# First weight products, gates and mix of a two-block network, rearranged

### Which function is being tuned?

```python
def rmsnorm(x, g):
    y = x * lax.rsqrt(jnp.mean(x * x, axis=-1, keepdims=True) + EPS)
    return y * g
...
def swiglu(u, w_gate, w_up, w_down):
    return (jax.nn.silu(u @ w_gate) * (u @ w_up)) @ w_down
# first step: h = swiglu(rms_norm(x, norm_pre[0, 0]), ffn1_gate[0], ...)
...
# second block, u = rmsnorm(x, norm_mix)
y_ssm = mamba2_branch(...) @ w_ssm_out            # 2048 -> 1024
y_att = dilated_attention_branch(q, k, v) @ w_att_out   # 512 -> 1024
# the three patterns of attention are joined by a softmax over their log sums
gates = jax.nn.sigmoid(gate_logits + b_gate)      # 2048 columns
mixed = gates[0] * y_ssm + gates[1] * y_att
x = x + mixed @ w_mix_out
```

### Which lines change?

At the start: the first norm row is fetched once (4 KB) and spread over the partitions by two products with a row of ones; the first two units land, and are rounded, in halves; TensorE runs six products whose result is not used; VectorE makes the low part of the first unit in place of GpSimd; ScalarE squares each half of x in one instruction and takes the second root before it rounds the second unit; the first products are ordered by halves. In the second block: the gate units and the mix units take the form of `rows_unit` (now `by_rows`, which can wait for the low weights after its first eight matmuls), with an addition of the two halves of the bank by ScalarE and VectorE; the softmax over the patterns keeps its sums in PSUM and uses reductions; the weighing of the second head's probabilities goes from VectorE to ScalarE; the mixing is done in PSUM in place, and one weight rounding is put between the halves of the mixed result. `sel`, `run` and `run_ssm` grow to 128 partitions.

```diff
+        gate_pair = (1, 4)
+        log_sum = bank[0][:, 384:396].rearrange("p (a b) -> p a b", a=2)
+        top = bank[0][:, 396:400].rearrange("p (a b) -> p a b", a=2)
+        total = bank[0][:, 400:404].rearrange("p (a b) -> p a b", a=2)
+        norm = bank[0][:, 404:416].rearrange("p (a b) -> p a b", a=2)
...
             sp.dma_start(x[:, 0, :], a["x"][:, 0, :]).then_inc(sems["x_in0"], 16)
-            sp.dma_start(raw[0][:], a["w"][0]).then_inc(sems["raw_landed0"], 16)
             sp.dma_start(cst[:, 0:P], a["cst"][:, 0:P]).then_inc(sems["ident_in"], 16)
-            sp.dma_start(raw[1][:], a["w"][1]).then_inc(sems["raw_landed1"], 16)
-            sp.dma_start(x[:, 1, :], a["x"][:, 1, :]).then_inc(sems["x_in1"], 16)
+            for n in range(2):
+                for half in range(2):
+                    k = slice(half * UNIT // 2, (half + 1) * UNIT // 2)
+                    sp.dma_start(raw[n][:, k], a["w"][n][:, k]).then_inc(sems[f"raw_{('first', 'landed')[half]}{n}"], 16)
+                if n == 0:
+                    sp.dma_start(x[:, 1, :], a["x"][:, 1, :]).then_inc(sems["x_in1"], 16)
...
             for n in range(N_UNITS):
                 pool.wait_ge(sems["w_hi"], p.count("w_hi"))
+                if n == 0:
+                    continue
...
+                    if r == 0:
+                        act.dma_start(rows[0:1, 0, :], a["rows"][0:1, :]).then_inc(sems["row_landed0"], 16)
...
+                act.wait_ge(sems[f"x_in{t}"], 16)
+                fn(junk, x[:, t, :], AF.Square, accum_out=st[:, 48 + t:49 + t])
+                root(st[:, 54 + t:55 + t], st[:, 48 + t:49 + t], D).then_inc(sems["rms_pre"], 1)
+
+            def first_split(n):
+
+                for half in range(2):
+                    k = slice(half * UNIT // 2, (half + 1) * UNIT // 2)
+                    name = f"raw_{('first', 'landed')[half]}{n}"
+                    act.wait_ge(sems[name], p.count(name, 16))
+                    fn(whi[n][:, k], raw[n][:, k], AF.Copy).then_inc(sems[("w_hi_half", "w_hi")[half]], 1)
+                state["split"] += 1
...
-                    split()
+                    first_split(0)
                     u_hi(0)
-                    split()
                     first_root(1)
+                    first_split(1)
...
+                b = gate_pair[j % 2]
                 act.wait_ge(sems["unit_done"], p.value("unit_done", u + 1))
+                fn(sw2[0], halves(b, 1), AF.Copy).then_inc(sems["gate_low"], 1)
+                split_to(u + 1)
+                act.wait_ge(sems["gate_sum"], p.count("gate_sum"))
                 for q in range(2):
                     i = 2 * j + q
-                    r = fn(gates[:, i, :], bank[gate_bank[j % 4]][:, q * SEQ:(q + 1) * SEQ], AF.Sigmoid,
-                           bias=small[:, Z_BG + i:Z_BG + i + 1])
+                    r = fn(gates[:, i, :], bank[b + q][:, 0:SEQ], AF.Sigmoid, bias=small[:, Z_BG + i:Z_BG + i + 1])
                 r.then_inc(sems["gates_out"], 1)
-                split_to(u + 1)
...
+            def weigh_probs():
+
+                act.wait_ge(sems["att_norm"], p.count("att_norm"))
+                for g in range(3):
+                    for t in range(NT):
+                        c = 36 + 2 * g + t
+                        r = fn(Pb[1][:, g, seen(t)], Pb[1][:, g, seen(t)], AF.Identity, scale=gat[:, 1, c:c + 1])
+                    r.then_inc(sems["act_prob"], 1)
...
-            split_to(b2 + 55)
+            for c in range(4):
+                u = b2 + 46 + 2 * c
+                split_to(u + 1)
+                act.wait_ge(sems["unit_done"], p.value("unit_done", u + 2))
+                fn(sw2[c % 2], halves(4 + 2 * (c % 2), 1), AF.Copy).then_inc(sems["mix_low"], 1)
+                split_to(u + 2)
             for n in range(4):
+                if n % 2 == 0:
+                    split_to(b2 + 55 + n // 2)
                 act.wait_ge(sems["mixed"], p.count("mixed"))
-                fn(uT[0][:, 2 * n:2 * n + 2, :], mixed[:, 2 * n:2 * n + 2, :], AF.Copy).then_inc(sems["hi_part"], 1)
+                fn(uT[0][:, 2 * n:2 * n + 2, :], half2(4 + n), AF.Copy).then_inc(sems["hi_part"], 1)
...
+            def first_scale(t):
+
+                r = st[:, 54 + t:55 + t]
+                dve.wait_ge(sems["rms_pre"], p.count("rms_pre"))
+                dve.reciprocal(r, r)
+                dve.drain()
+                for h in range(2):
+                    c = slice(h * 512, (h + 1) * 512)
+                    stt(ub[:, t, c], bank[2 + h][:, :], r, x[:, t, c], ALU.mult, ALU.mult).then_inc(sems["u_ready"], 1)
+
+            def first_lo(half):
+
+                dve.wait_ge(sems[("w_hi_half", "w_hi")[half]], 1)
+                for c in range(half * UNIT // 2, (half + 1) * UNIT // 2, UNIT // 4):
+                    k = slice(c, c + UNIT // 4)
+                    r = tt(wlo[0][:, k], raw[0][:, k], whi[0][:, k].bitcast(F32), ALU.subtract)
+                r.then_inc(sems["first_lo"], 1)
...
+            def gate_sum(j):
+                dve.wait_ge(sems["gate_low"], p.count("gate_low"))
+                o = halves(gate_pair[j % 2], 0)
+                tt(o, o, sw2[0], ALU.add).then_inc(sems["gate_sum"], 1)
...
-                dve.wait_ge(sems["unit_done"], p.value("unit_done", b2 + 46 + 2 * c + 2))
+                dve.wait_ge(sems["mix_low"], p.count("mix_low"))
+                o = halves(4 + 2 * (c % 2), 0)
+                tt(o, o, sw2[c % 2], ALU.add)
+                dve.drain()
...
                 dve.wait_ge(sems["unit_done"], p.value("unit_done", b2 + 54 + half + 1))
-                for n in (2 * half, 2 * half + 1):
+                pair = (2 * half, 2 * half + 1)
+                for n in pair:
+                    tt(half2(4 + n), half2(4 + n), gates[:, 8 + 2 * n:10 + 2 * n, :], ALU.mult)
+                for n in pair:
                     dve.drain()
-                    tt(mixt, half2(n), gates[:, 8 + 2 * n:10 + 2 * n, :], ALU.mult).then_inc(sems[f"dve_read{n}"], 1)
-                    dve.drain()
-                    tt(mixed[:, 2 * n:2 * n + 2, :], mixed[:, 2 * n:2 * n + 2, :], mixt, ALU.add).then_inc(sems["mixed"], 1)
-                dve.drain()
-                for n in (2 * half, 2 * half + 1):
+                    tt(half2(4 + n), half2(4 + n), mixed[:, 2 * n:2 * n + 2, :], ALU.add).then_inc(sems["mixed"], 1)
+                for n in pair:
                     dve.wait_ge(sems["hi_part"], p.count("hi_part"))
                     k = slice(2 * n, 2 * n + 2)
-                    tt(uT[1][:, k, :], mixed[:, k, :], uT[0][:, k, :].bitcast(F32), ALU.subtract).then_inc(sems["mixed_lo"], 1)
+                    tt(uT[1][:, k, :], half2(4 + n), uT[0][:, k, :].bitcast(F32), ALU.subtract).then_inc(sems["mixed_lo"], 1)
...
+            def by_rows(b, w, j, parts, start=True, stop=True, low_waited=True):
+
+                both = bank[b].rearrange("p (a b) -> p a b", a=2)
+                tiles = [slice(k * 256 + j * P, k * 256 + (j + 1) * P) for k in range(KT)]
+                for k, c in enumerate(tiles):
+                    pe.matmul(both, w[0][:, c], parts[:, :, k, :], start=start and k == 0, stop=False)
+                if not low_waited:
+                    pe.wait_ge(sems["w_lo"], p.count("w_lo"))
+                for k, c in enumerate(tiles):
+                    r = pe.matmul(both[:, 0], w[1][:, c], parts[:, 0, k, :], start=False, stop=stop and k == KT - 1)
+                return r
+
+            def rows_unit(b0):
+
+                n = state["unit"]
+                state["unit"] += 1
+                w = whi[n % RING], wlo[n % LAND]
+                pe.wait_ge(sems["w_hi"], n + 1)
+                for j in range(2):
+                    r = by_rows(b0 + j, w, j, uT_parts, low_waited=j == 1)
+                r.then_inc(sems["unit_done"], 1)
...
+            def part_phase(w, part, b, t, half, ks):
+
+                for k in ks:
+                    pe.matmul(bank[b][:, :], uT[0][:, 4 * half + k, t * P:(t + 1) * P], w[part][:, k * 512:(k + 1) * 512],
+                              start=part == 0 and half == 0 and k == 0, stop=False)
...
+                    pe.wait_ge(sems["ident_in"], 16)
                     u_transposes(0)
                     wa, wb = (whi[0], wlo[0]), (whi[1], wlo[1])
                     state["unit"] = 2
+                    pe.wait_ge(sems["u_hi"], p.count("u_hi"))
+                    pe.wait_ge(sems["w_hi_half"], 1)
+                    part_phase(wa, 0, a, 0, 0, (0, 1))
                     pe.wait_ge(sems["w_hi"], 1)
-                    hi_phase(wa, a, 0, 0, True)
+                    part_phase(wa, 0, a, 0, 0, (2, 3))
+                    pe.wait_ge(sems["first_lo"], 1)
+                    part_phase(wa, 1, a, 0, 0, (0, 1))
                     lo_phase(wa, a, 0, 0, True)
+                    pe.wait_ge(sems["u_hi"], p.count("u_hi"))
+                    pe.wait_ge(sems["w_hi_half"], 2)
+                    part_phase(wb, 0, a, 0, 1, (0, 1))
```

(83 more changed lines are left out.)

70 lines of the change are left out of this document (31 added, 39 removed).

### What did one profiled run look like?

How to read it: one execution, slowest core, us unless ns; L and a number is a source line. 1 busy time by engine, 2 the same in 40 slices (tenths; PEclk the granted TensorE clock), 3 DMA queues, 4 the chain that set the end, 5 groups by cost and what they waited for, 6 DMA issues and landing times.

```text
span 1946.8 us, 29409 instructions
## 1 busy us (share of the span) xinstructions
PE 1918.5 (99%) x11818; PEld 1710.1 (88%) x11818; DVE 740.0 (38%) x1416; ACT 1086.4 (56%) x1446; POOL 1556.3 (80%) x1231
## 2 busy tenths in 40 slices
PE   7999999999999999999999999999999999999998
PEld 6888899988888888889999888888998999988887
DVE  2221767521311222138573231113666864032112
ACT  6645684456644565456744665446666665445443
POOL 7998786666899799979676759997677787878995
PEclk9999999999999999999999999999999999999999
DMA  8554533143655565545323535555343344445552
GB/s 327 178 201 173 201 146 130 48 178 123 221 191 194 189 225 189 191 182 185 130 88 110 193 134 204 185 191 217 135 149 146 138 151 149 175 162 215 192 185 100
DMA packets 48520, 332.10 MB, mean 171 GB/s; under 512 B 5376, under 2 KB 6272, under 8 KB 10112
## 3 DMA queue, kind: packets, MB, share of 16 engines
q1 hardware_dynamic: 43920, 314.61, 44.4%
q10 hardware_dynamic: 4464, 15.61, 2.3%
HBM read 329.15 MB, written 1.05 MB: 170 GB/s over the span
## 4 chain that ended last, share of the span: by engine, by line
PE 88%; DVE 5%; ACT 4%; ACTq 1%; DVEq 1%; issue 1%; POOL 1%; DMA 0%
PE bank L2042 17%; PE bank L1814 16%; PE bank L1815 16%; PE bank L1816 16%; PE bank L2044 9%; ACT arena L407 2%; PE bank L2250 1%; PE bank L2266 1%; PE bank L1931 1%; PE bank L1949 1%; PE bank L1933 1%; PE bank L1897 1%; ACT whi L407 1%; PE bank L2511 1%; ACTq L451 1%
## 5 line engine op out<-in xcount | busy, mean ns | idle before, releaser
L380 POOL TENSOR_TENSOR wlo<-raw,whi 128x512 fp32r<-128x512 f32 x1188 | 1513.3, 1311 | 334.8 <-ACT whi L407 334.5
L407 ACT ACTIVATE whi<-raw 128x2048 fp32r<-128x2048 f32 x297 | 567.2, 1912 | 187.7 <-PE bank L1816 178.0
L407 ACT ACTIVATE arena<-bank 128x512 f32<-128x512 f32 (+4 forms) x377 | 203.6, 549 | 420.1 <-PE bank L2044 234.8
L2042 PE MATMUL bank<-uT,whi 128*128 128x512 f32 x1440 | 360.0, 392 | 1.2 <-POOL wlo L380 1.2
L2042 PEld LDWEIGHTS bank<-uT,whi 128*128 128x128 f32 x1440 | 261.7, 189 | 50.4 <-POOL wlo L380 1.6
L1814 PE MATMUL bank<-uT,whi 128*128 128x256 f32 x960 | 277.8, 289 | 0.0
L1815 PE MATMUL bank<-uT,whi 128*128 128x256 f32 x960 | 271.5, 283 | 0.0
L1816 PE MATMUL bank<-uT,wlo 128*128 128x256 f32 x960 | 271.4, 283 | 0.0
L2044 PEld LDWEIGHTS bank<-uT,wlo 128*128 128x128 f32 x1440 | 196.4, 190 | 14.1
L2044 PE MATMUL bank<-uT,wlo 128*128 128x256 f32 x1440 | 200.8, 282 | 0.0
L1814 PEld LDWEIGHTS bank<-uT,whi 128*128 128x128 f32 x960 | 183.9, 192 | 3.3 <-issue 2.1
(11 more groups left out here) (299 smaller groups left out, 2747.8 us busy)
## 6 DMA issues: line engine op xcount, KB each, us to landing
raw<-in_w SPq DMA_DIRECT2D x297, 1024.0 KB, 4.8
rows<-in_rows ACTq DMA_DIRECT2D x23, 512.0 KB, 4.7
arena<-in_mem ACTq DMA_DIRECT2D x2, 1024.0 KB, 7.1
x<-in_x SPq DMA_DIRECT2D x2, 512.0 KB, 7.2
out<-x SPq DMA_DIRECT2D x2, 512.0 KB, 2.7
arena<-in_amask ACTq DMA_DIRECT2D x1, 576.0 KB, 6.8
cst<-in_cst SPq DMA_DIRECT2D x1, 468.0 KB, 12.5
arena<-in_lvl SPq DMA_DIRECT2D x1, 384.0 KB, 13.5
```

The lines of the kernel that those rows point to most:

```text
L380: r = pool.tensor_tensor(wlo[n % LAND][:, k], raw[n % LAND][:, k], whi[n % RING][:, k].bitcast(F32), ALU.subtract)
L407: return act.activation(o, i, f, **k)
L2042: pe.matmul(both, w[0][:, c], uT_parts[:, :, k, :], start=k == 0, stop=False)
```

### How long did it take before?

| | before |
|---|---|
| median time, us (3 runs, 1946.99 to 1948.67) | 1948.38 |
| time of the profiled execution, us | 1948.59 |
| its span, us | 1946.8 |
| TensorE busy, us (share of the span) | 1918.5 (99%) |
| GpSimd busy, us (share) | 1556.3 (80%) |
| ScalarE busy, us (share) | 1086.4 (56%) |
| VectorE busy, us (share) | 740.0 (38%) |
| first TensorE instruction begins, us | 8.76 |
| first product of the third unit begins, us | 27.10 |

### What was expected?

TensorE, busy 99% of the span, was taken as the bound; 4 + 2.9 + 2.2 + 1.3 gave 10.4 us, less a little for a rougher start. Forecast 1938.5 us, range 1935 to 1943.5 us.

### Did it help?

New time over old: 0.9954, so close to no change.

| | before | after |
|---|---|---|
| median time, us | 1947.02 (5 runs, 1946.98 to 1948.67) | 1937.78 (5 runs, 1937.00 to 1940.43) |
| ratio, with 95% interval | | 0.9954 (0.9941 to 0.9968) |
| profiled execution: time, span, us | 1948.59, 1946.8 | 1937.37, 1935.6 |
| TensorE busy, us | 1918.5 | 1915.9 |
| first product of the third unit begins, us | 27.10 | 23.92 (timeline), 24.08 (chain) |

The medians differ by 9.2 us.

The account below looks back on a forecast made before the run.

Parts of the forecast that it names:

- 4 us at the start: Start: GpSimd loses one unit, about 5 us; third unit's first product begins at 23 us, not 27.10, saving 4 us.
- wider products: Second block, eight gate and eight mix units: 5.58 us by rows against 5.76 us in 256-column matmuls, saving 2.9 us.
- taken as free of cost and of gain: Start: the six idle products lie in time that TensorE spent waiting; no saving was put on them.
- wait of 2.2 us in the first pair of heads: First pair's attention: wait for VectorE's low part goes, since VectorE loses six scalings ahead of it; saves 2.2 us.
- wait of 1.3 us at the end of the mixing: Last mixing unit: wait for low weights goes, since its rounding now comes between the halves; saves 1.3 us.
- hand-overs of banks: Gate and mix units: twelve waits of 1.2 us would cost 14 us, giving 1952.5 us; chance of slower 0.02.
- fit in the 5.6 us of a unit: Gate and mix units: added copies and additions, about 1.3 us a unit, fit beside ScalarE's and VectorE's work.

### Why was the prediction right in its time and wrong in parts?

The time of 1937.8 us and the direction were forecast well (1938.5 us). Four gains were forecast: 4 us at the start, 2.9 us by the wider products, and 2.2 and 1.3 us by two waits that would go. In the traces they came out at 3.3, 2.7, 2.5 and 1.9 us. The first two are less than forecast, the first and third came in part or wholly by another way, and the largest part of the result was not among them.

In what follows, a unit is one of the 297 blocks of 1 MB of weights, the high and low weights are its two parts, and a lead is the time by which the changed kernel has used a unit sooner than the kernel before, in the two profiled executions. At the end this lead is 11.2 us, where the medians differ by 9.2 us.

**The main cause, with 4.9 of these 11.2 us, is the growth of the 48 products that spread running sums from 64 or 40 rows to 128.** With these rows alone put back the kernel took 1943.06 us, 5.3 us more than the change, and its trace lost 4.9 us just there. TensorE works with 128-row products on both sides of them. A pair of the narrower ones took 0.43 us in the chain of waits in place of 0.29 us, and the eight products behind the first pair 1.03 us in place of 0.84 us. The four pairs of a group of heads came to 1.07 us in three of the four groups, and to 0.12 us in the third. The prediction passed over this line of the diff: it does more arithmetic on zeros, and the printed duration of one product (276 against 280 ns) shows no gain. The Trainium skill, page "TensorEngine Tiling (Array Packing)", section "Key Properties", says that changing the tiling mode, as against the tile, drains TensorE. By that rule the short products would pay at each passage; the traces agree in kind, with 0.14 us on the pair and 0.19 us behind it.

**The start was put at 4 us; in the profiled execution it was 3.3 us, and relieving GpSimd had little part in it.** The prediction took one unit off GpSimd's queue so that the third unit's low weights come sooner. But in the kernel before GpSimd sat idle for 0.83 us until ScalarE had rounded that unit. And with the whole start put back, GpSimd's queue as long as before, the low weights of the third unit were there at 28.1 us, and TensorE first used them at 28.55 us. An estimate for the new start says the same: had GpSimd made that unit's low part too, its three times 5.0 us from 10.1 us on would have ended at 25.2 us, and TensorE first used the third unit's low weights at 25.7 us. The wait of 1.2 us for GpSimd went because TensorE now starts the third unit on its high weights. That is worth 1.5 us, the same in all seven traces that have it. The sum was also mis-sized: the third unit began at 24 and not at 23 us, because the first weight product came no sooner than before (10.63 against 10.85 us). It waits for the landing of the first unit's second half, at 9.0 us here and up to 9.9 us in other executions with this start. The other 1.8 us of the lead are partly luck. Until TensorE's granted clock rises, its 512-column products begin 0.43 us apart, and 0.23 us afterwards, and it rose at 12.45 us here and at 13.35 us in before. Estimated from seven traces at equal clock and landing, the rearranged start is worth 1.1 us, about what went of the waits for VectorE's scaling of the second half of x (0.34 and 1.02 us before, 0.25 us after). About 0.6 us are luck. With the whole start put back the kernel took 1939.4 us, 1.6 us more.

**The six products whose result is not used were taken as free of cost and of gain; this stays open.** Without them the kernel took 1939.83 us, 2.0 us more. But in its trace the clock rose at 14.21 us, among the 9.9 to 16.5 us of five executions with them, and with its own clock and landing taken into account its first two units took as long as theirs.

**The wider products were put at 2.9 us and gave 2.7.** The eight gate units gained 1.34 us and the eight mix units 1.38 us (0.16 us of it hidden under a wait, told below), 0.17 us a unit, since they had TensorE as their limit. With narrow products there, the traces moved apart by 2.5 us.

**The wait of 2.2 us in the first pair of heads went, by 2.5 us, but not because six scalings left VectorE.** With all twelve scalings put back on VectorE the gain of 2.46 us was still there. What removed it, by the timelines, is the shorter way to the maxima: the sign was moved into the exponential, and six operations of 128 by 2 numbers went that had taken 1.25 to 3.8 us each on VectorE beside GpSimd's subtractions (0.17 us later, while GpSimd ran nothing). VectorE reaches its scalings 4.9 us sooner after its first read of the scores, and 4.7 us of that lie in this stretch. No run put the six operations alone back. The Trainium skill, page "SBUF — State Buffer", section "SBUF: two separate sides", describes such waits: VectorE, when its instruction is in a mode that uses two ports or has two inputs in SBUF, and GpSimd share a pair of ports, and the one that starts first holds it for its whole instruction. The 1.28 us of one such operation against 0.17 us, and GpSimd's 1.31 us for one subtraction, agree with that. The scalings matter later: put back, they delay the gates' sums, and the kernel took 1941.22 us.

**The wait of 1.3 us at the end of the mixing went, with 1.9 us gained there.** The weights' rounding is now done between the halves of the mixed result, and VectorE's additions and subtractions there, now in PSUM, take 0.7 us each in place of 0.9 and 1.2 us. No run takes these two apart.

**The hand-overs of banks, named as the way to slower, cost once and not twelve times.** The last gate unit shares its banks with the first mix unit, and TensorE waited 1.5 us for its sigmoids. With the two pairs of banks in the opposite order that wait was gone, the trace gained 1.7 us there, and the kernel took 1936.36 us. The other hand-overs fit in the 5.6 us of a unit, as forecast: every gate unit gains its 0.17 us.

**Small losses that stay partly open.** In the first block 0.85 us was given back over its two layers, most of it a few units behind the delta-rule part's last spread products (with the old row counts there, 0.36 us a layer). At the start of the state-space part 1.2 and 0.35 us were given back. The 1.2 us are a wait of 1.0 us of TensorE for VectorE that before doesn't have. They were 0 in one execution, that of the kernel with the gate banks in the opposite order; there ScalarE's copy of a weight unit waited 3.46 us for its landing and not 4.03 us, and stood less in the way of its next table load. That it hangs on the landing is argued from this, not shown by a run of its own.

The sum by the traces: 1.8 (start) + 1.5 (high weights first) + 4.9 (128 rows) + 2.5 (attention) + 2.7 (forms) - 1.7 (hand-over) + 1.9 (end of the mixing) - 2.4 (given back) = 11.2 us, the difference of the two spans. So the total was near by luck in part: a missed gain of 4.9 us met 4.1 us of missed losses.

### What carries over to other kernels?

Where TensorE bounds a kernel, read its cost from the spacing along the chain of waits, not from printed durations. Here products of fewer rows between full ones cost time in themselves and in the products behind them, and padding their operands with zeros to 128 rows removed that. Before an operation is moved to another engine to end a wait, look at what stands ahead of it: six changes of sign, on 128 by 2 numbers each, took 10.1 us of VectorE here, as much as the twelve scalings behind them, and could be folded into the next function. Before work is taken off an engine's queue, look whether that engine was waiting for another. When buffers get a longer way of being read, check the last one of the old stage against the first one of the next. And compare two traces by the progress of one steady counter, as the lead then shows each gain and loss in its place.

### What did the runs show of the hardware?

- Two products of 64 rows between products of 128 rows took 0.43 us, and 0.29 us as products of 128 rows, at the same column count; the eight behind them took 1.03 and 0.84 us.
- The time at which TensorE's granted clock rose to its full level was 9.9, 12.5, 13.1, 15.1 and 16.5 us in five executions with the same start, though TensorE had been at work since 1.7 us in all of them. In the change, four wide products took 2.02 us before that rise and 1.07 us behind it. The clock row of the profile's page shows full level in the stretch before the rise all the same, since the first record is that of the rise; the spacing of 0.43 us for 512 columns there (0.23 us afterwards) tells the 1.2 GHz level.
- An idle time of 2.0 us of TensorE from 1625.5 us was followed by a clock at half, 1.2 GHz, from 1627.6 to 1631.0 us. In another run it was at half from 1366.8 to 1370.2 us, behind a wait of 1.0 us and a stretch of small products; the change itself had a wait of 1.0 us there too and kept 2.4 GHz.
- A VectorE operation on 128 by 2 numbers took 1.25 to 3.8 us while GpSimd ran subtractions of 1.31 us each, and 0.17 us while GpSimd ran nothing.
